# Constant products at the waits of an MLA projection, a result stored tile by tile, and two products held open at a feed-forward entry in place of three

### Which function is being tuned?

```python
def sqrelu_ffn(x, w1, w2):
    return jnp.square(jax.nn.relu(x @ w1)) @ w2

def mla_project(x, pos, w_in, q_norm, kv_norm, w_uq, qn_norm, qr_norm, kr_norm):
    h = x @ w_in
    q_a = h[..., :MLA_Q_LORA]
    c_raw = h[..., MLA_Q_LORA:MLA_Q_LORA + MLA_KV_LORA]
    kp_raw = h[..., MLA_Q_LORA + MLA_KV_LORA:]
    q = jnp.einsum('btl,lhd->bthd', rmsnorm(q_a, q_norm), w_uq)
    q_nope = rmsnorm(q[..., :MLA_NOPE], qn_norm)
    q_pe = rope(rmsnorm(q[..., MLA_NOPE:], qr_norm), pos)
    c = rmsnorm(c_raw, kv_norm)
    k_pe = rope(rmsnorm(kp_raw, kr_norm), pos)
    return q_nope, q_pe, c, k_pe

def reference(...):
    for i in range(DEPTH):
        ...
        hp = hp + op.astype(hp.dtype)
        hs = hs + os_.astype(hs.dtype)
        hp = hp + sqrelu_ffn(rmsnorm(hp, norm_ffn[i]), ffn_w1[i], ffn_w2[i]).astype(hp.dtype)
        hs = hs + sqrelu_ffn(rmsnorm(hs, norm_ffn[i]), ffn_w1[i], ffn_w2[i]).astype(hs.dtype)
    return (hp, hs, ...)
```

### Which lines change?

Three things are changed. (1) A new helper `spin(bank, n)` issues n f32 matmuls of a constant 128x128 identity with 512 constant columns into a bank that nobody reads; it is called at five places in the MLA projection (4, 3, 7, 2 and 3 matmuls) and at one in the MLA output stage (3), each time just ahead of a wait. (2) At each feed-forward entry two products are held open for tile 7, in place of `SPLIT` = 3, and the third runs through after them. (3) The store of y moves into the last feed-forward: each of its 8 tiles (160 KB) is stored once its residual is added, and the stage that stored it whole is gone.

```diff
--- before.py
+++ after.py
@@ -265,6 +265,11 @@
                          self.io["panels"][p]).then_inc(self.loaded[p % RING], 16)
             self.issued = p + 1
 
+    def spin(self, bank, n):
+
+        for _ in range(n):
+            self.nc.tensor.matmul(self.bank(bank), self.const("ident"), self.consts[:, 0:512], start=True, stop=True)
+
     def wait_panel(self, pe, p):
         pe.wait_ge(self.loaded[p % RING], 16 * (p // RING + 1))
 
@@ -512,13 +517,13 @@
                 ins = split.product(k.bank(m % 4, T), n0 + m, i, late.xh[:, i, :], late.xl[:, i, :], i == 0, i == KT - 1)
             return ins
 
-        for m in range(SPLIT):
+        for m in range(2):
             split.ready(pe, n0 + m)
             pe.wait_ge(*vec_did.at("res", 4 + m))
             up(m, range(KT - 1))
-        for m in range(SPLIT):
+        for m in range(2):
             up(m, [KT - 1]).then_inc(*pe_did.tick("part", n0 + m))
-        for m in range(SPLIT, 32):
+        for m in range(2, 32):
             split.ready(pe, n0 + m)
             if m >= 4:
                 pe.wait_ge(*act_did.at("relu", m - 4))
@@ -584,6 +589,14 @@
             s.activation(k.warm[:, 0:1], k.eps(0), ACT.Sqrt)
             for m in (KT - 2, KT - 1):
                 square(m)
+
+    def store(self, sp, stored):
+
+        k = self.k
+        for m in range(KT):
+            sp.wait_ge(*self.vec_did.at("fres", m))
+            sp.dma_start(k.io["y"][:, m * T:(m + 1) * T], k.hidden[:, m, :]).then_inc(stored, 16)
+        sp.wait_ge(stored, 16 * KT)
 
     def vector(self, vec):
         k, n0, split, act_ring = self.k, self.n0, self.split, self.act_ring
@@ -1462,10 +1475,13 @@
     halves = [(g, slice(4 * g, 4 * g + 4)) for g in range(2)]
     allbanks = k.ps[:, :, 0:T]
     ffn = Ffn(k, l, KT, split, pool_did)
+    y_stored = k.sem("y_stored")
     with nc.Block() as block:
         @block.sync
         def _(sp):
             k.load_panels(sp, vec_did, lc, 5 + PANELS_FFN, {lc: pe_did})
+            if ffn.last:
+                ffn.store(sp, y_stored)
 
         @block.tensor
         def _(pe):
@@ -1620,18 +1636,22 @@
         @block.tensor
         def _(pe):
             mm = nc.tensor.matmul
+            k.spin(6, 4)
             pe.wait_ge(*vec_did.at("rs"))
             for n, (what, m) in enumerate(kinds):
                 if what == "qn" and m == 0:
 
+                    k.spin(7, 3)
                     pe.wait_ge(*act_did.at("sqa"))
                     for i in range(4):
                         mm(k.bank(4, T), k.const("mean512"), SQ[:, i, :], start=i == 0, stop=i == 3)
                     for i in range(2):
                         mm(k.bank(5, T), k.const("mean256"), SQ[:, 4 + i, :], start=i == 0, stop=i == 1)
                     mm(k.bank(6, T), k.const("mean32"), SQ[:, 6, :], start=True, stop=True).then_inc(*pe_did.tick("lat"))
+                    k.spin(0, 7)
                     pe.wait_ge(*vec_did.at("kpn"))
                     mm(k.bank(7, T), k.const("perm"), KA, start=True, stop=True).then_inc(*pe_did.tick("kperm"))
+                    k.spin(0, 2)
                     pe.wait_ge(*vec_did.at("ql", 3))
                     pe.wait_ge(landed, 48)
                 if n >= 4:
@@ -2289,6 +2310,7 @@
                     ins = nc.tensor.matmul(k.ps[r, 7, f * 64:(f + 1) * 64], wuv[:, rc, h * 64:(h + 1) * 64], OL[:, rc, h, :],
                                            start=rc == 0, stop=rc == 1)
             ins.then_inc(*pe_did.tick("uv"))
+            k.spin(6, 3)
             out_project_pe(k, pe, split, oh, ol, KT, lambda e, i: e.wait_ge(*vec_did.at("xl", i)))
             ffn.tensor(pe)
 
@@ -2893,16 +2915,6 @@
             ffn.tensor(pe)
 
 
-def stage_store(k):
-    nc = k.nc
-    stored = k.sem("y_stored")
-    with nc.Block() as block:
-        @block.sync
-        def _(sp):
-            sp.dma_start(k.io["y"], k.hidden[:, :, :].rearrange("p a b -> p (a b)")).then_inc(stored, 16)
-            sp.wait_ge(stored, 16)
-
-
 INPUTS = {
     "x": (P, KT * T), "consts": CONSTS.shape, "params": (P, NPARAM), "panels": (PANELS, P, 16 * P),
     "shift": (2, P, KT * NB), "wkv": (2, P, KT * NB * CK), "w_uk": (P, 2048), "w_ukT": (P, 2048), "w_uv": (P, 2048),
@@ -2939,7 +2951,6 @@
                 stage_mamba_decay(k)
                 stage_mamba_scan(k)
                 stage_mamba_output(k, l)
-        stage_store(k)
         assert k.panel == PANELS, (k.panel, PANELS)
     return k.new
```

### What did one profiled run look like?

How to read it: one execution, slowest core, us unless ns; L and a number is a source line. 1 busy time by engine, 2 the same in 40 slices (tenths; PEclk the granted TensorE clock), 3 DMA queues, 4 the chain that set the end, 5 groups by cost and what they waited for, 6 DMA issues and landing times. The chain is left out here.

```text
span 2641.6 us, 48594 instructions
## 1 busy us (share of the span) xinstructions
PE 2399.9 (91%) x20945; PEld 2159.0 (82%) x20945; DVE 1516.9 (57%) x2465; ACT 1042.8 (39%) x1823; POOL 199.1 (8%) x218
## 2 busy tenths in 40 slices
PE   5989999998789999899989977599997989989999
PEld 5789779997557888799989953299997678959998
DVE  6765456544256777556444965556546495455643
ACT  3633145433335444345334641234433523324432
POOL 0000210000010000010000135110000000021000
PEclk8999899998879999899999966599998899979999
DMA  4220024444111222034434413333443220013442
GB/s 163 102 91 4 38 96 148 155 145 174 38 40 41 81 81 80 30 131 153 151 116 160 144 69 113 142 128 141 147 151 106 96 96 35 8 65 128 145 159 100
DMA packets 44565, 276.77 MB, mean 105 GB/s; under 512 B 5264, under 2 KB 5296, under 8 KB 14144
## 3 DMA queue, kind: packets, MB, share of 16 engines
q1 hardware_dynamic: 44112, 273.03, 29.2%
q0 software_dynamic: 240, 0.64, 0.1%
HBM read 257.40 MB, written 16.24 MB: 104 GB/s over the span
## 5 line engine op out<-in xcount | busy, mean ns | idle before, releaser
L340 PE MATMUL banks<-rounded,rounded 128*128 128x320 f32 x3184 | 1005.3, 316 | 81.8 <-DVE rounded L805 28.4
L341 PE MATMUL banks<-rounded,rounded 128*128 128x320 f32 x3184 | 996.2, 313 | 0.0
L342 PE MATMUL banks<-rounded,rounded 128*128 128x320 f32 x3184 | 995.9, 313 | 0.0
L330 DVE TENSOR_TENSOR rounded<-weight_ring,rounded 128x1024 fp32r<-128x1024 f32 x398 | 486.3, 1224 | 471.6 <-ACT rounded L323 471.5
L340 PEld LDWEIGHTS banks<-rounded,rounded 128*128 128x128 f32 x3184 | 609.2, 191 | 98.3 <-DVE rounded L805 29.7
L341 PEld LDWEIGHTS banks<-rounded,rounded 128*128 128x128 f32 x3184 | 610.5, 192 | 1.0 <-issue 0.2
L342 PEld LDWEIGHTS banks<-rounded,rounded 128*128 128x128 f32 x3184 | 609.4, 191 | 0.0
L323 ACT ACTIVATE rounded<-weight_ring 128x1024 fp32r<-128x1024 f32 x398 | 419.3, 1057 | 401.7 <-PE banks L342 371.8
L573 ACT ACTIVATE arena<-banks 128x320 f32<-128x320 f32 x128 | 55.9, 437 | 239.9 <-PE banks L342 239.9
L1168 PE MATMUL banks<-arena 64*64 64x64 f32 x4032 | 139.3, 222 | 10.1 <-PEq L769 7.5
L600 DVE TENSOR_TENSOR arena<-arena 128x320 f32<-128x320 f32 x128 | 62.7, 490 | 139.2 <-ACT arena L573 139.1
(11 more groups left out here) (414 smaller groups left out, 2914.9 us busy)
## 6 DMA issues: line engine op xcount, KB each, us to landing
weight_ring<-in_panels SPq DMA_DIRECT2D x207, 1024.0 KB, 4.7
arena<-in_pages SPq DMA_DIRECT2D x64, 320.0 KB, 3.5
arena<-in_ssm SPq DMA_DIRECT2D x8, 1024.0 KB, 7.9
out_ssm_sample<-arena SPq DMA_DIRECT2D x8, 1024.0 KB, 5.3
arena<-in_wkv SPq DMA_DIRECT2D x2, 2048.0 KB, 7.6
out_wkv_sample<-arena SPq DMA_DIRECT2D x4, 1024.0 KB, 3.9
consts<-in_consts SPq DMA_DIRECT2D x1, 1704.5 KB, 9.7
residual<-in_x SPq DMA_DIRECT2D x1, 1280.0 KB, 5.6
```

Source lines behind the costliest of these rows:

```text
L330: self.k.nc.vector.tensor_tensor(self.k.w_lo[:, i % SPLIT], self.raw(i), self.k.w_hi[:, i % SPLIT].bitcast(F32), ALU.subtract)\
L340: mm(out, hi, x_hi, start=start, stop=False)
L341: mm(out, hi, x_lo, start=False, stop=False)
L342: return mm(out, lo, x_hi, start=False, stop=stop)
```

### How long did it take before?

| what | value |
|---|---|
| median of 3 runs | 2649.55 us (2643.4 to 2651.14) |
| profiled execution, its own time | 2643.5 us |
| span of its profile | 2641.6 us |
| TensorE (PE) busy | 2399.9 us, 91% |
| VectorE (DVE) busy | 1516.9 us, 57% |
| ScalarE (ACT) busy | 1042.8 us, 39% |
| granted TensorE clock, mean | 0.921 of full speed |
| lines 340 to 342, the split products | 3184 each, 313 to 316 ns each as recorded |
| out_y store, 1280 KB | 4.5 us from issue to landing |

### What did the forecast say?

The prediction took TensorE to bound the kernel. Gains of 7.5 us at the feed-forward entries, 2.5 at the store and 11 from the constant products summed to 21 us, giving 2629 us, range 2616 to 2641.

### Did it help?

Change in run time: -0.9%.

The kernel with the change takes 2620.95 us (median of 4 runs, 2618.71 to 2623.21) against 2646.48 us before (median of 4, 2641.87 to 2651.14). The ratio is 0.991, 95% interval 0.9892 to 0.9929: 0.7% to 1.1% faster, about 24 us. The forecast was 2629 (2616 to 2641). It took 21 us from 2649.55, the median of the kernel before at that time.

A forecast was written before the change was run, and what follows sets the result against it.

The forecast's parts named there:

- The feed-forward entries: At four feed-forward entries, the wait for the split of part 3, at most 1.9 us each, should go: 7.5 us.
- The constant products: In the MLA projection and output stage, constant matmuls ahead of waits keep the clock up: together 11 us less.
- The means behind the first norm: In the MLA projection, the means run at full clock instead of 0.50 and end about 3.3 us sooner.
- the query part: In the MLA projection, the first query part behind the second wait gains 1.9 us.
- The products at the projection's entry: Constant matmuls at the MLA projection's entry give 1 us, bounded by VectorE.
- Spreads and rotations: Behind the 3.80 us wait in the MLA projection: about 6 us less, cut to 5 because 16-row spreads may lose the clock.
- The output stage: In the MLA output stage, three products at half clock take 5.3 us against a wait of 3.4; counted as 0.
- The store: At the kernel's end, with only a 160 KB tile of y left to store: about 2.5 us less.
- The other side: At the constant products, clock falls anyway, each costs 1.76 us: about 2650 us, up to 2658; slower by over 0.3%: 0.02.

### Why was the prediction right, and which of its terms were not?

Measured was a gain of about 24 us (ratio 0.991, 0.9892 to 0.9929), 2620.95 us against a forecast of 2629 and of 21 us gained. In the profiles it has two main parts: the four feed-forwards are 11.6 us shorter, because a wait at each entry and the fall of the clock behind it are gone, and the mixer of the latent attention (MLA), where constant products now fill the waits of TensorE, is 10.7 us shorter. The store adds 3.2. The direction, the range and the kind of each gain held. Three terms were off, and that the constant products' total came near the forecast is luck: one of their steps gave 3.5 us too little, another 3 too much, and 2.1 us of the 10.7 lie in code that wasn't changed.

**The feed-forward entries gave 11.6 us where 7.5 were forecast.** The forecast counted the four waits of 1.9 us for the split of weight part 3, which can only start once part 0 is closed. That mechanism was right: with two products held in place of three and nothing else changed, the four waits vanished (waits for weight splits 13.0 us to 5.5), and the kernel took 2635.85 us instead of 2646.6. What it missed is that such a wait is often paid twice. In the profiles of six kernels that hold three, the feed-forward takes about 227.9 or 229.4 us (227.4 or 228.9 in the last layer); in the long ones the granted clock falls from 1.00 (2.4 GHz) to 0.50 (1.2 GHz) right behind the wait, for about 3 us, though TensorE is busy again by then. That was so in 15 of 24 entries and in none of 8 with two held (225.8, and 225.2 in the last layer). So removing the wait of 1.85 us was worth 2.1 us, and its shadow 1.5 more in most entries. The row that would have told this ahead was the windows behind the second entry of the kernel before (clock 0.57 from 1156 to 1160); only the total of the waits was read. The Trainium skill (TensorE: Matmul & The Clock Gate, "What's actually happening") says that the clock is set by how busy the array has been recently; the traces agree in so far as at these entries the clock fell only where TensorE had idled 1.85 us just before, though with work already under way.

**The constant products gave about 10 us, near the 11 forecast, but not where they were forecast.** With them alone the kernel took 2630.97 us (0.9927 to 0.9964 of before); with the same instructions at 16 columns in place of 512 it took 2644.52 (0.9983 to 1.0005), so the gain comes from TensorE's working through the wait, which keeps it at full clock. The MLA mixer took 516.5 and 513.1 us in the two profiles with all of them, and 521.7 to 527.2 in four without any or with narrow ones: 9.5 us between the means. By step, in the kernel with the change against the kernel before:

- The means behind the first norm ran at clock 1.00 instead of 0.50; VectorE's first reciprocal came 2.7 us sooner by it (3.3 forecast). From there to the second reciprocal, with the query part, 1.5 were gained (1.9 forecast). The mechanism of these two steps held, but the kernel before was a bad case: in two profiles without wide products the clock rose sooner, and against these the gains are only 1.5 and 1.0. The products at the projection's entry gave 0.2 where 1 was forecast, and against those two profiles nothing.
- Spreads and rotations (small matmuls that bring the norms to the heads, and those that rotate the queries) gave 3.1 us and 1.6 were given back, 1.5 net where 5 were forecast. This step failed. The forecast had counted shorter spreads and shorter rotations; the three products held the clock only for the first spreads (5.27 us instead of 8.95). It fell to 0.50 in the midst of them, the rotations took 4.63 us, no less than before, and the last spreads 9.29 instead of 7.39, so that VectorE's last key scaling waited 1.7 us for them. That a 16-row spread may not hold the clock was named in the forecast, at a price of 1 us; it cost 4.5 of the 6. In the profile with the products alone the clock rose sooner, the 1.7 weren't lost, and the net gain was 3.4.
- The output stage gave 3.0 up to its first residual add, and 2.7 up to its last, where 0 was forecast, so this step missed. The forecast multiplied three products by the half-clock price (5.3 us); in a run with only these three they took 3.36, because the clock rose while they ran, and the stretch to the first add fell from 14.6 to 12.6 us. About 1.0 to 1.6 of the 2.7 are theirs, the rest is the clock at which the stage's first products happen to run: they ran at full clock, too, in two profiles without any wide product.

**The store gave 3.2 us where 2.5 were forecast.** With this part alone the end came 2.2 us after the last add instead of 5.4. From issue to landing the last 160 KB took 1.76 us and all of y had taken 4.45; the forecast's size for what remains exposed was a bit careful. The Trainium skill (DMA: Bandwidth & Descriptors, "Anatomy of one DMA — SWDGE (gpsimd) path") gives, for a transfer issued by GpSimd, about 2.0 us fixed and the bytes over 436 GB/s; an estimate from that page is 2.4 us for 160 KB and 5.0 for all of y. These stores are issued by SyncE: the difference between the two sizes agrees (2.7 us measured, 2.6 estimated), and the fixed part is some 0.6 us less here.

**The other side did not come.** It was that the clock falls in spite of the products and each takes 1.76 us. The products at the entry, at the first norm, behind the means and ahead of the spreads all ran at clock 1.00; only the two ahead of the query part met half clock (3.42 us for two, 669 to 673 at 0.71), and they held up the query part by some 0.2 us. The clock did fall behind the products ahead of the spreads, as told above, but nothing overran.

What stays open: the parts measured alone (13.5 us for the entries and 14.3 for the constant products by their ratios, 3.2 for the store by its trace) add up to 31 us, more than the 24 of the whole, but the ratios of the two parts and of the whole are each uncertain by some 5 us. Some 2.1 us of the MLA mixer's 10.7 lie between the projection and the output stage, in code that wasn't changed, and were gained in two profiles without wide products too. Of the 2.1 us at each feed-forward entry 0.25 go beyond the length of the wait and aren't explained. Whether narrow or partial work (16 rows) is what let the clock fall in the spreads was not tried. The untouched first mixer takes 388.6 to 397.2 us from profile to profile, with the clock falling at different moments; why it does was not tried.

### What carries over to other kernels?

Price a wait of TensorE not only by its length but by the granted clock in the microseconds behind it, and look at every recurrence: a wait of 1.9 us cost 3.6 us in 15 of 24 cases. The cheapest cure here was an order that removes the wait (hold fewer partial results open, so that the buffer behind them comes free while there is still work); where the wait has to stay, wide work on constants fills it, if it fits, and what follows must itself keep the clock. A store at the very end is best cut so that only its last piece is exposed.

### What did the runs show of the hardware that was not expected?

- A wait of 1.9 us was enough for the clock to fall, and it fell up to 1.4 us after TensorE had resumed work: in the kernel before PE idled from 1153.0 to 1154.8, ran at 1.00 until 1156.2 and then at half. Whether it falls at a given entry changes from profile to profile.
- It can fall nearly 4 us after the last gap, in the midst of work: in the kernel with the change PE's last gap ahead of the head spreads of 16 rows ended at 721.4, the clock fell at 725.3, and from 725 to 729 it was 0.54 in the mean with PE busy for 4.00 of 4.00 us.
- Three constant products of 512 columns took 2.84 us at full clock and only 3.36 where they began at half, because the clock rose while they ran.
